# Input, attention output and probabilities through the DMA transpose in chunks 1 to 7, merge sums waited for singly, last tile in halves, order tables anew

## Chip, cores and metric

The kernel runs on the 8 cores of one Trainium2 chip, one launch, one batch element (4096 tokens) per core, without traffic between cores. The metric is the device time of the slowest core in microseconds (us).

## The reference

One residual decoder layer with two parallel branches, cut to what matters here:

```python
h = rms_norm(x, pre_norm_g)
rnn_x, rnn_gate, q, k, v, attn_gate, merge_logits = split(h @ w_in)      # 1024 -> 6656 columns
c = causal_depthwise_conv(rnn_x)                                          # width 4
y_rnn = rg_lru(c)             # r, i = sigmoid(block-diagonal matmuls); h_t = a_t * h_(t-1) + u_t
br_rnn = (y_rnn * silu(rnn_gate)) @ w_rnn_out
y_attn = sliding_window_sink_attention(q, k, v, sinks)    # window 128, 16 heads of 64, 4 kv heads, ALiBi
br_attn = (y_attn * silu(attn_gate)) @ w_attn_out
g_rnn, g_attn = split(sigmoid(merge_logits + b_gate))
out = (g_rnn * br_rnn + g_attn * br_attn) @ w_out
x = x + rms_norm(out, post_norm_g)
```

## The kernel before

A core takes its 4096 tokens in 8 chunks of 512 (NCH = 8, TC = 512). Within a chunk the work is cut into steps named by a phase and a number:

- Fq, Fh, Ft: norm of a 128-token tile of x (Square on ScalarE, reciprocal root on GpSimd, scaling into hb on VectorE), then its transpose into hT (features on partitions).
- K, Q, V, RX, RG, AG, ML: projections of h; RX feeds the convolution (CV, CB), the gates (GA), the square root (RS) and the scan (RY).
- S: a pair of score matmuls into the banks SB; VectorE masks and takes the minimum, ScalarE takes four exponentials into probs. 16 such steps per chunk.
- T: transpose of a step's probabilities, after which VectorE multiplies them with two masks into PT (L927). 16 per chunk.
- PV: probabilities times values, two T steps each, 8 per chunk. YT: transpose of its gated result yg into yga, 8 per chunk.
- MO: both output projections of a merge channel block; VectorE multiplies with the gates, GpSimd adds the two (L1052, mrg). O: output matmul (8 per chunk, a 128-token tile has two halves), OB: norm and residual, LR and ST: load of the residual and store of the result.
- C: cast load of a weight piece from wP into the ring of 8 slots; D: keep of the cast piece in scr; W: reload of a piece from scr. 38 pieces of 512 KB a chunk; C and D run once, in the first chunks.

The order of all this is written out by hand in tables, one per engine, each as a first part (chunk 0 and much of chunk 1, some of 2), a period for chunks 2 to 6 and a last part (`steps`). A "+" or "-" behind a step moves it a chunk on or back. Engines take their work strictly in that order; the waits on semaphores stand in the code of each step. SP's queue holds every hardware DMA: loads, keeps, stores and DMA transposes.

A transpose is done in one of two ways. On TensorE: eight (Ft, L633) or four (T, L563; YT, L592) 128x128 matmuls against the identity into one of six PSUM banks that all tiles share in turn (`ring_tiles`), then an eviction by ScalarE (Ft, YT) or a read by VectorE (T). By DMA: SP issues one DMA_TRANSPOSE from SBUF to SBUF (L427, L437, L448) and nobody evicts. `XBAR` says which chunks take which way, and steps that do not apply are skipped:

```python
XBAR = {"Ft": range(2, 8), "YT": range(2, 7), "T": range(2, 7)}
```

On the DMA way the four exponentials of a step wait for each other (L775). Before the first O of a chunk TensorE waits for all eight merge sums (L616). The norm of an output tile ends with three instructions of one column on GpSimd (L1060 to L1064).

Of the kernel before, what the change touches and what calls it, by code (L numbers as in the profile page):

```python
# [170 lines left out]
def steps(nch, first=FIRST_TENSOR, period=TENSOR, last=LAST_TENSOR):  # L171

    for words, n in [(first, 0)] + [(period, n) for n in range(2, nch - 1)] + [(last, nch - 1)]:
        for word in words:
# [970 lines left out]
```

## Time and profile before

| | |
|---|---|
| runs, median (lowest to highest) | 1275.99 us (1273.75 to 1297.61) |
| profiled execution, its own time | 1283.58 us |
| its span, slowest core (core 6) | 1282.0 us |
| the other cores' spans | 1261.4 to 1276.9 us |
| TensorE busy | 1220.0 us, 95% |
| VectorE busy | 1042.1 us, 81% |
| ScalarE busy | 849.6 us, 66% |
| GpSimd busy | 437.3 us, 34% |
| HBM traffic | 195 GB/s over the span |

The span is what the profile sees from the first to the last instruction of a core. A busy time is the time in which at least one instruction of that engine runs. TensorE overlaps its matmuls, so its price of one is read from start to start. The granted clock is the share of full speed (2.4 GHz) that the chip allowed TensorE in a stretch. The DMA share is the mean busy share of the core's 16 DMA engines.

### The profile page before, as it was taken

The page shows a single profiled execution, that of the slowest core. Times are in us where ns is not written, and L with a number is a line of the kernel's source. Part 1 is how long each engine was busy: PE and PEld are TensorE (multiplying, and loading weights), DVE is VectorE, ACT ScalarE, POOL GpSimd, SP SyncE. Part 2 cuts the span into 40 slices and gives each one's busy share as a digit, 9 for nine tenths or more (in the row PEclk, how much of TensorE's full clock was granted, in tenths as well). Part 3 has the DMA queues.
Part 4 walks back from the last instruction along what each step waited for, and adds up shares of the span by engine and source line. Part 5 has one row for each costly group of instructions (what it writes and reads, how often), then busy time and mean ns, then how long its engine had stood idle before and what let it go on. Part 6 is the DMA issues. An engine that isn't in the chain of part 4 may idle for free.

```text
span 1282.0 us, 31649 instructions; the slowest of 8 cores (1261.4 to 1282.0 us)
## 1 busy us (share of the span) xinstructions
PE 1220.0 (95%) x7660; PEld 684.4 (53%) x7776; DVE 1042.1 (81%) x2608; ACT 849.6 (66%) x2036; POOL 437.3 (34%) x615
## 2 busy tenths in 40 slices
PE   4799999989999999999999999999999999999996
...
GB/s 203 190 197 222 232 152 167 192 180 279 160 233 174 187 245 152 306 152 174 272 186 186 218 200 167 274 177 183 236 183 267 190 153 242 149 149 149 99 345 84
DMA packets 154161, 253.39 MB, mean 198 GB/s; under 512 B 97792, under 2 KB 97920, under 8 KB 153984
## 3 DMA queue, kind: packets, MB, share of 16 engines
q1 hardware_dynamic: 148224, 230.92, 64.2%
...
HBM read 213.05 MB, written 36.70 MB: 195 GB/s over the span
## 4 chain that ended last, share of the span: by engine, by line
PE 78%; DVE 8%; DMA 6%; issue 6%; ACT 1%; SPq 1%; DVEq 0%; POOL 0%; ACTq 0%; POOLq 0%
PE bk L492 54%; PE bk L501 8%; PE bk L621 5%; PE sbk L554 4%; PE bk L582 2%; DMA xt<-x 1%; DMA PT<-probs 1%; PE bk L529 1%; DMA yga<-yg 1%; PE bk L542 1%; DVE Wt L869 1%; DVE hb L834 1%; PE bk L540 1%; PE bk L563 1%; DVE PT L927 1%
## 5 line engine op out<-in xcount | busy, mean ns | idle before, releaser
L492 PE MATMUL bk<-hT,wring 128*128 128x512 bf16 x2600 | 610.7, 387 | 10.9 <-DVE PT L927 2.1
L492 PEld LDWEIGHTS bk<-hT,wring 128*128 128x128 bf16 x2688 | 263.9, 99 | 320.8 <-issue 56.7
L778 ACT ACTIVATE probs<-SC,nm 128x129 bf16<-128x129 f32 x512 | 204.3, 402 | 63.6 <-DVE nm L909 20.6
L842 DVE SCALAR_TENSOR_TENSOR cacc<-xr,pv,cacc 128x512 f32<-128x512 f32 x192 | 150.6, 788 | 14.7 <-DVE cacc L842 0.5
L794 ACT ACTIVATE Mt<-bk,dc 128x512 f32<-128x512 f32 x128 | 85.5, 684 | 109.6 <-PE bk L492 94.7
L1052 POOL TENSOR_TENSOR mrg<-Mt 128x512 bf16<-128x512 f32 x64 | 82.8, 1295 | 214.5 <-DVE Mt L957 199.6
L909 DVE CUSTOM_DVE_ANT_0 SC<-sbk,dmask_sb,dc 128x128 f32<-128x128 f32 x512 | 148.3, 344 | 0.5 <-DVE sbk L905 0.3
L905 DVE COPY_PREDICATED sbk<-selm,sbk 128x256 f32<-128x256 uint8 x256 | 96.6, 421 | 41.1 <-PE sbk L554 38.0
L492 PE MATMUL bk<-yga,wring 128*128 128x512 bf16 x504 | 121.6, 382 | 4.8 <-DMA yga<-yg 2.7
L1032 POOL TENSOR_TENSOR e<-At 128x512 f32<-128x512 f32 x64 | 69.6, 1094 | 161.6 <-ACT At L721 161.6
L621 PE MATMUL bk<-wring,mrg 128*128 128x256 bf16 x1024 | 117.6, 273 | 4.6 <-POOL mrg L1052 2.6
L501 PE MATMUL bk<-wring,hT 128*128 128x256 bf16 x1024 | 121.7, 279 | 0.0
L492 PE MATMUL bk<-ygr,wring 128*128 128x512 bf16 x502 | 120.2, 382 | 0.9 <-DVE ygr L876 0.3
L1037 POOL TENSOR_TENSOR Wt<-Wt,e 128x512 f32<-128x512 f32 x64 | 84.2, 1335 | 99.6 <-ACT e L726 55.6
L957 DVE SCALAR_TENSOR_TENSOR Mt<-Mt,bk 128x512 f32<-128x512 f32 x128 | 83.4, 681 | 38.5 <-PE bk L492 26.3
L621 PEld LDWEIGHTS bk<-wring,mrg 128*128 128x128 bf16 x1024 | 99.2, 98 | 22.1 <-issue 6.3
L501 PEld LDWEIGHTS bk<-wring,hT 128*128 128x128 bf16 x1024 | 101.5, 100 | 16.5 <-issue 1.0
L1025 POOL TENSOR_SCALAR cacc<-xr,pv 128x512 f32<-128x512 f32 x64 | 64.4, 1008 | 108.7 <-DVE Wt L857 95.2
L778 ACT ACTIVATION_READ_ACCUMULATOR probs<-SC,nm 128x1 f32 x512 | 96.7, 189 | 0.0
L554 PE MATMUL sbk<-kbuf,qT 128*128 128x512 bf16 x256 | 80.3, 389 | 9.8 <-ACT kbuf L738 6.3
L492 PEld LDWEIGHTS bk<-yga,wring 128*128 128x128 bf16 x512 | 49.9, 98 | 66.9 <-issue 10.7
L927 DVE TENSOR_TENSOR PT<-PT,tri 128x512 bf16<-128x512 bf16 x160 | 73.3, 512 | 14.6 <-DMA PT<-probs 14.6
...
## 6 DMA issues: line engine op xcount, KB each, us to landing
wring<-scr SPq DMA_DIRECT2D x266, 512.0 KB, 6.4
...
scr<-wring SPq DMA_DIRECT2D x38, 512.0 KB, 10.3
...
PT<-probs SPq DMA_TRANSPOSE x80, 4.6
yga<-yg SPq DMA_TRANSPOSE x40, 4.0
```

The lines of the kernel that those rows point to most:

```text
L492: ins = e.matmul(bank(key)[:], lhsT=ws[:, d, j * 128:(j + 1) * 128], rhs=rhs[:, d, :], start=(d == 0), stop=(d == 7))
L501: ins = e.matmul(bank(("AG", ch, i))[:, k * 256:(k + 1) * 256], lhsT=hT[ch % 2][:, d, t0:t0 + 128], rhs=ws[:, d, :], start=(d == 0), stop= ...
L554: e.matmul(SB[jj][:].rearrange("p (r k) -> p r k", r=2), lhsT=qT[:, 4 * p + 2 * h + jj, b * 128:(b + 1) * 128], rhs=kbuf[p][:, :, b * 128: ...
L621: ins = e.matmul(bank(("O", ch, k))[:, j * 256:(j + 1) * 256], lhsT=mrg[:, m, tt * 128:(tt + 1) * 128], rhs=ws[:, m, :], start=(m == 0), s ...
L778: e.activation(out=P(H)[:, k * w:k * w + 129], in_=SC[s][:, k, :], func=AF.Exp, scale=-1.0, bias=nm[s][:, k:k + 1], accum_out=den[U % 2][: ...
L794: e.activation(out=M(n, k), in_=bank(("ml", ch, 2 * i + k))[:], func=AF.Tanh, scale=0.5, bias=dc[:, DC_HBG + k * 8 + i:DC_HBG + k * 8 + i ...
L842: ins = e.scalar_tensor_tensor(out=cacc[n % 2][:], in0=xr[n % 2][:, k:k + TC], scalar=pv[:, PV_CW + i * 4 + k:PV_CW + i * 4 + k + 1], in1= ...
L905: e.copy_predicated(out=sc[:, :, 0, :], mask=selm[:], data=sc[:, :, 1, :]).then_inc(S["sel"], 1)
L909: e.tensor_tensor_reduce(out=SC[s][:, k, 0:128], in0=SB[k // 2][:, k % 2 * 256:k % 2 * 256 + 128], in1=msk, scale=-SLOPES[head(p, h, k)], ...
L927: ins = e.tensor_tensor(out=PT(U)[:, 8 * kb + 4 * h:8 * kb + 4 * h + 4, :], in0=src, in1=tri[:, kb:kb + 1, :].broadcast_to([128, 4, 128]), ...
L957: e.scalar_tensor_tensor(out=M(n, k), in0=M(n, k), scalar=1.0, in1=bank(("mo", ch, 2 * i + k))[:], op0=ALU.add, op1=ALU.mult).then_inc(fre ...
L1037: e.tensor_tensor(out=W(n), in0=W(n), in1=e2[:, n % 2, :], op=ALU.mult).then_inc(S["u"], 1)
```

## The change

- `XBAR` covers chunks 1 to 7 for all three transposes; only chunk 0 transposes on TensorE.
- `O` on TensorE waits for the merge sums one by one, each ahead of the first matmul that reads it.
- The very last merge sum is computed by VectorE, not by GpSimd.
- The Square of an output tile carries the factor 1/D in its scale; GpSimd adds the epsilon to the first half's sum as soon as it is there, so that two instructions instead of three follow the second half.
- The last 128-token tile gets its residual and its store in two halves of 512 columns.
- All order tables are new, with the same steps in them. Core of the diff (of the tables only what the text speaks of):

```diff
 FIRST_SYNC = """
-    YT0 LX0 LX1 LD2 LD0 YT1 Ft0 Ft1 Ft2 Ft3 LX2 LX3 D0 LX0+ LX1+ T0 D1 D2 D3 LX2+ LX3+ T1 D4 D5 D6 D7 D8 D9 D10 LX0++ D11 W0 D12 T2
+    LX0 LD2 LX1 LX2 LX3 LX0+ T0 T1 T2 LD0 Ft0 Ft1 Ft2 Ft3 YT0 YT1 T3 YT2 LX1+ D0 Ft0+ D1 D2 LX2+ D3 D4 D5 D6 D7 Ft1+ T4 D8 D9 T5 T6
...
+    D19 T10 T11 T0+ T1+ D20 D21 YT7 W0 D22 D23 T2+ T3+ YT0+ T4+ T5+ D24 D25 T12 T6+ D26 D27 D28 T13 T14 T15 W0 W0 W0 T7+ D29 W0 W0
+    T8+ YT1+ YT2+ YT3+ D30 Ft0++ W0 LX2++ Ft1++ D31 LX3++ T9+ T10+ T11+ Ft2++ D32 D33 YT4+ D34 W0 W0 Ft3++ W0 D35 T12+ D36 D37
...
 LAST_SYNC = """
...
+    W0 ST3-- W0 LR3- YT5 YT6 YT7 ST0- W0 W0 W0 W0 W0 ST1- ST2- LR0 LR1 W0 W0 W0 W0 W0 W0 W0 W0 W0 W0 LR2 ST3- LR3 W0 ST0 ST1 ST2
+    ST3
...
 FIRST_TENSOR = """
-    Ft0 Ft1 Ft2 Ft3 K0 K1 Q0 Q1 Q2 Q3 S0 RG0 RX0 S1 RX1 S2 Ft0+ V0 T0 T1 RG1 S3 V1 RX2 S4 GA0 RX3 S5 GA1 PV0 Ft1+ AG0 AG1 AG2 T2 T3
+    Ft0 Ft1 Ft2 Ft3 K0 Q0 Q1 K1 Q2 RX0 RX1 S0 Q3 Ft0+ Ft1+ S1 T0 S2 S3 RG0 S4 V0 V1 RG1 S5 T1 T2 AG0 Ft2+ Ft3+ RX2 RX3 T3 GA0 GA1
...
 FIRST_GPSIMD = """
-    Fq0 C0 Fq1 C1 C2 C3 C4 Fq2 C5 Fq3 Fq0+ Fq1+ LG0 C6 C7 CV0 RX0 RX1 CV1 C8 C9 C10 C11 CV2 GA0 CV3 GA1 RX2 RX3 RS0 Fq2+ Fq3+ C12
+    Fq0 Fq1 C0 C1 C2 Fq2 C3 C4 Fq3 C5 C6 C7 Fq0+ Fq1+ LG0 RX0 C8 RX1 CV0 C9 CV1 CV2 CV3 RX2 RX3 GA0 GA1 C10 C11 C12 C13 C14 C15 C16
...
-XBAR = {"Ft": range(2, 8), "YT": range(2, 7), "T": range(2, 7)}
+XBAR = {"Ft": range(1, 8), "YT": range(1, 8), "T": range(1, 8)}
...
-                    e.wait_ge(S["ob"], N + 1)
-                    e.dma_start(out=out[N * 128:(N + 1) * 128, :], in_=xres[i][:]).then_inc(S["st%d" % i], 16)
+                    for k, (lo, hi) in enumerate(((0, 512), (512, 1024)) if N == 4 * nch - 1 else ((0, 1024),)):
+                        e.wait_ge(S["ob"], N + k + 1)
+                        e.dma_start(out=out[N * 128:(N + 1) * 128, lo:hi], in_=xres[i][:, lo:hi]).then_inc(S["st%d" % i], 16)
...
-                if k == 0:
-                    e.wait_ge(S["mrg"], ch * 8 + 8)
...
+                        if k == 0 and j == 0:
+                            e.wait_ge(S["mrg"], ch * 8 + m + 1)
...
+                    if n == nch * 8 - 1:
+                        wait_read(e, ("mo", ch, 2 * i))
+                        wait_read(e, ("mo", ch, 2 * i + 1))
+                        e.wait_ge(S["mrg"], n)
+                        e.tensor_tensor(out=mrg[:, i, :], in0=M(n, 0), in1=M(n, 1), op=ALU.add).then_inc(S["mrg"], 1)
...
-                    e.wait_ge(S["osq"], 2 * N + 2)
+                    e.wait_ge(S["osq"], 2 * N + 1)
...
-                    e.tensor_tensor(out=s, in0=sso[:, k:k + 1], in1=sso[:, k + 1:k + 2], op=ALU.add).then_inc(S["ssr"], 1)
+                    e.tensor_scalar(out=s, in0=sso[:, k:k + 1], scalar1=4.0 * EPS, scalar2=None, op0=ALU.add).then_inc(S["ssr1"], 1)
+                    e.wait_ge(S["osq"], 2 * N + 2)
+                    e.wait_ge(S["ssr1"], N + 1)
+                    e.tensor_tensor(out=s, in0=s, in1=sso[:, k + 1:k + 2], op=ALU.add).then_inc(S["ssr"], 1)
                     e.wait_ge(S["ssr"], N + 1)
-                    e.tensor_scalar(out=s, in0=s, scalar1=1.0 / D, scalar2=4.0 * EPS, op0=ALU.mult, op1=ALU.add).then_inc(S["ssr1"], 1)
```

## Rows read from the trace of the kernel before

**Rows 1.** Cores: span and mean granted TensorE clock of two cores.
```profile
core 4: 1263.5 us, clock 0.994
...
core 6: 1282.0 us, clock 0.972
```

**Rows 2.** Windows, core 6: stretch, length, busy per engine (count), PEclk, DMA share, GB/s.
```profile
160.00:200.00 40.00, 39.21 (x239) 21.36 (x241) 29.93 (x80) 28.83 (x69) 14.10 (x25) 0.81 0.84 166
...
100.00:346.00 246.00, 236.84 (x1517) 134.39 (x1538) 201.10 (x527) 168.09 (x412) 82.76 (x120) 0.92 0.87 204
...
400.00:1044.00 644.00, 633.88 (x4013) 358.76 (x4072) 571.37 (x1407) 458.69 (x1096) 239.10 (x316) 1.00 0.75 203
1080.00:1200.00 120.00, 116.88 (x766) 65.14 (x777) 100.92 (x252) 79.43 (x198) 36.12 (x46) 1.00 0.44 150
```

**Rows 3.** Timeline of TensorE in a dense stretch: start, duration, instruction, count.
```profile
238.72 1.89 PE L492 MATMUL bk<-yga,wring 128*128 128x512 bf16 x8
240.44 0.38 PE L540 MATMUL bk<-cvb,wga 128*128 128x512 bf16 x1
...
240.88 0.39 PE L563 MATMUL bk<-ident,probs 128*128 128x128 bf16 x4
241.10 0.63 PE L582 MATMUL bk<-vbuf,PT 128*128 128x64 bf16 x16
241.57 0.60 PE L554 MATMUL sbk<-kbuf,qT 128*128 128x512 bf16 x2
```

**Rows 4.** Groups by line and form: busy us, mean ns | idle before, releaser.
```profile
L1052 POOL TENSOR_TENSOR mrg<-Mt 128x512 bf16<-128x512 f32 x64 | 82.8, 1295 | 214.5 <-DVE Mt L957 199.6 <-PE bk L492 14.8
...
L778 ACT ACTIVATION_READ_ACCUMULATOR probs<-SC,nm 128x1 f32 x512 | 96.7, 189 | 0.0
...
L927 DVE TENSOR_TENSOR PT<-PT,tri 128x512 bf16<-128x512 bf16 x160 | 73.3, 512 | 14.6 <-DMA PT<-probs 14.6
...
L966 DVE TENSOR_TENSOR ot<-bk,gpost 128x512 f32<-128x512 f32 x64 | 42.3, 684 | 12.4 <-ACT junk L804 12.0 <-DVE xres L974 0.3
...
L927 DVE TENSOR_TENSOR PT<-bk,tri 128x512 bf16<-128x512 bf16 x96 | 35.2, 415 | 5.8 <-PE bk L563 5.8
```

**Rows 5.** DMA queues: packets, MB, share of 16 engines over the span.
```profile
q1 hardware_dynamic: 148224, 230.92, 64.2%
```

**Rows 6.** Landing: PT in 300-400 us, PT in 400-700, weight pieces in 100-200.
```profile
DMA to landing us min/median/max: 2.4/8.0/11.1
...
DMA to landing us min/median/max: 2.4/4.8/10.0
...
DMA to landing us min/median/max: 3.7/11.5/19.3
```

**Rows 7.** Waits (total us, times, longest): TensorE in 280-400 us, SP in 0-346.
```profile
PE bk L621 <- DVE PT L927: 1.3, 1, 1.3
PE bk L492 <- DVE PT L927: 1.2, 1, 1.2
...
SPq L391 <- DMA wring<-wP: 85.1, 12, 12.9
```

**Rows 8.** Timeline of the end: in brackets idle before and releaser.
```profile
1260.96 14.13 PE L621 MATMUL bk<-wring,mrg 128*128 128x256 bf16 x128 [2.62 <-POOL mrg L1052]
...
1276.19 0.19 POOL L1060 TENSOR_TENSOR sso<-sso 128x1 f32<-128x1 f32 x1 [2.25 <-ACT junk L804]
1276.54 0.19 POOL L1062 TENSOR_SCALAR sso<-sso 128x1 f32<-128x1 f32 x1 [0.16 <-POOL sso L1060]
```

**Rows 9.** Timeline of the start.
```profile
38.17 1.06 ACT L686 ACTIVATE hb<-xt 128x1024 bf16<-128x1024 f32 x1 [4.12 <-DMA xt<-x]
...
42.26 1.01 PE L554 MATMUL sbk<-kbuf,qT 128*128 128x512 bf16 x2 [6.32 <-ACT kbuf L738]
```

**Rows 10.** Windows of TensorE alone: stretch, length, busy (count), PEclk, DMA share, GB/s.
```profile
40.00:44.00 4.00, 1.74 (x5) 0.50 1.02 171
```

More of the change, by code:

```diff
@@ new lines @@
+    AG1 AG2 AG3 PV0 PV1 S6 RX4 T4 YT0 RX5 Q4 Q5 S7 T5 T6 Q6 Ft0++ Q7 T7 S8 Ft1++ GA2 PV2 GA3 ML0 YT1 S9 PV3 YT2 RX6 ML1 S10 RG2 RG3
+    T8 S11 AG4 RX7 S12 AG5 AG6 T9 T10 YT3 GA4 GA5 S13 T11 AG7 PV4 K0+ PV5 K1+ S14 Q0+ RG4 RG5 S15 RX0+ RX1+ Q1+ Q2+ T12 T13 T14 Q3+
+    YT4 AG0+ GA6 Q4+ T15 GA7 PV6 AG1+ YT5 AG2+ PV7 AG3+ YT6 Q5+ S0+ RG6 S1+ RG7 V0+ V1+ RX2+ RX3+ S2+ S3+ GA0+ Q6+ Q7+ RG0+ YT7
+    RG1+ MO0 YT0+ MO1 PV0+ GA1+ S4+ ML2 ML3 S5+ MO2 S6+ MO3 PV1+ RX4+ S7+ MO4 ML4 ML5 PV2+ S8+ GA2+ MO5 GA3+ Ft2++ T0+ T1+ T2+ RX5+
@@ L91 @@
-    PV2 T4 T5 S8 T6 T7 T8 ML5- T9 GA3 S9 Ft1+ RG2 MO4- MO5- S10 RG3 ML6- ML7- YT4 GA4 PV3 S11 RX6 RX7 GA5 MO6- MO7- S12 PV4 AG4 T10
-    T11 RG4 RG5 S13 AG5 AG6 AG7 ML0 GA6 O0- GA7 O1- O2- O3- S14 O4- PV5 O5- O6- S15 Ft2+ Ft3+ T12
+    RG6- O7-- K0 Q0 Q1 Q2 Q3 T13- K1 S0 PV6- RG7- RX0 RX1 S1 ML1- V0 PV7- S2 V1 AG0 YT5- YT6- AG1 AG2 AG3 RX2 S3 MO0- S4 MO1- YT7-
+    GA0 T14- GA1 PV0 T15- T0 T1 RG0 T2 RX3 Ft0+ ML2- T3 MO2- Q4 RX4 Ft1+ RX5 RG1 S5 Q5 Q6 PV1 S6 ML3- Q7 S7 MO3- GA2 YT0 YT1 S8 YT2
+    ML4- ML5- S9 PV2 YT3 T4 GA3 MO4- MO5- S10 RG2 RG3 S11 T5 T6 T7 RX6 T8 T9 PV3 ML6- ML7- GA4 S12 RX7 GA5 MO6- MO7- PV4 AG4 AG5
@@ L93 @@
+    AG6 AG7 T10 T11 S13 RG4 RG5 Ft2+ T12 ML0 O0- GA6 O1- O2- GA7 Ft3+ O3- S14 YT4 O4- O5- PV5 O6- S15
 """.split()
 LAST_TENSOR = """
-    O7-- T13- T14- YT5- RG6- K0 Q0 Q1 PV6- Q2 RG7- RX0 S0 Q3 K1 S1 RX1 ML1- S2 Q4 PV7- V0 T15- V1 T0 S3 T1 AG0 AG1 YT6- Q5 AG2 AG3
-    MO0- T2 T3 RX2 S4 PV0 PV1 ML2- RX3 S5 MO1- RG0 S6 GA0 MO2- GA1 S7 T4 T5 YT7- ML3- YT0 YT1 PV2 RG1 Q6 S8 MO3- Q7 ML4- T6 MO4-
-    ML5- S9 GA2 GA3 T7 RX4 RX5 S10 PV3 T8 MO5- S11 RG2 RG3 T9 T10 YT2 S12 AG4 YT3 AG5 AG6 AG7 ML6- ML7- GA4 GA5 S13 PV4 T11 RX6 RX7
@@ L99 @@
-    S14 MO6- MO7- ML0 PV5 S15 YT4 RG4 RG5 ML1 GA6 T12 T13 O0- O1- O2- O3- GA7 PV6 RG6 T14 O4- T15 O5- RG7 PV7 YT5 YT6 O6- O7- YT7
-    ML2 MO0 MO1 MO2 MO3 ML3 ML4 MO4 ML5 MO5 MO6 ML6 ML7 MO7 O0 O1 O2 O3 O4 O5 O6 O7
+    RG6- O7-- K0 Q0 Q1 Q2 Q3 S0 RG7- K1 RX0 RX1 S1 ML1- PV6- PV7- S2 AG0 AG1 AG2 AG3 Q4 V0 V1 S3 T13- T14- MO0- GA0 GA1 RX2 RX3
+    YT5- YT6- YT7- T15- YT0 YT1 YT2 T0 PV0 T1 T2 Q5 S4 MO1- S5 YT3 ML2- MO2- PV1 S6 ML3- S7 Q6 T3 RG0 RG1 T4 ML4- T5 T6 Q7 S8 PV2
+    MO3- MO4- MO5- S9 YT4 T7 ML5- GA2 RX4 GA3 PV3 RX5 YT5 T8 S10 T9 AG4 AG5 S11 AG6 AG7 RX6 RG2 S12 RG3 ML6- ML7- GA4 GA5 PV4 S13
@@ L101 @@
+    MO6- RX7 S14 MO7- S15 PV5 RG4 RG5 ML0 O0- T10 O1- T11 ML1 T12 O2- O3- GA6 GA7 T13 T14 O4- PV6 PV7 RG6 RG7 T15 O5- O6- O7- ML2
+    MO0 MO1 MO2 ML3 MO3 MO4 ML4 ML5 MO5 MO6 ML6 ML7 MO7 O0 YT6 YT7 O1 O2 O3 O4 O5 O6 O7
 """.split()
 FIRST_SCALAR = """
-    Fq0 Fq1 Ft0 Fq2 Fq3 Ft1 Ft2 Ft3 Fq0+ Fq1+ Q0 Q1 Q2 K0 K1 Q3 RG0 RX0 RX1 S0 S1 S2 Ft0+ RG1 Fq2+ V0 CB0 S3 CB1 RX2 GA0 V1 RX3 GA1
-    Ft1+ AG0 AG1 S4 AG2 S5 AG3 RS0 CB2 RX4 RX5 CB3 YT0 Fq3+ S6 Q4 Q5 S7 Q6 Q7 GA2 GA3 S8 ML0 ML1 YT1 S9 Ft2+ RS1 RG2 RG3 RX6 Ft3+
@@ L126 @@
+    O1 O2 O3 O4 O5 O6 O7
 """.split()
 FIRST_VECTOR = """
[L129 to L132 removed]
@@ L142 @@
+    AG4 PV4 CV7 S13 AG5 AG6 AG7 RG4 RG5 Fh2+ T10 RY4 O0- Fh3+ RY5
 """.split()
 LAST_VECTOR = """
[L145 to L148 removed]
```

111 lines of the change are left out of this document (51 added, 60 removed).

## The prediction, made before the changed kernel ran

> **What bounds the kernel.** I read the cores first [rows 1]: the profiled execution ends with core 6 at 1282.0 us and a mean granted clock of 0.972, where core 4 needs 1263.5 us at 0.994, in the same program. The windows [rows 2] say where core 6 loses it: its clock is 0.81 from 160 to 200 us and 1.00 in the middle. That is no property of the tables, and I carry it as a spread. The same view gives the bound: between 400 and 1044 us TensorE is busy 633.88 of 644 us, VectorE 571.37 (89%), ScalarE 458.69 (71%). So TensorE sets the pace and VectorE is next; what is worth something is work that leaves TensorE's queue, or a gap in it.
>
> The timeline of a dense stretch gives prices at full clock [rows 3], from start to start: eight 128x512 matmuls (half a merge step or one projection tile) 1.72 us, a gate pair 0.44, four transposes 0.22, a PV tile of 16 small matmuls 0.47. A score pair is two of the 128x512 matmuls, 0.43.
>
> **The change part by part.**
> *Transposes off TensorE.* XBAR gains chunk 1 for Ft, and chunks 1 and 7 for YT and T. Removed are 4 Ft tiles of eight transposes, 32 T and 16 YT tiles of four. At 0.22 us for four, chunk 1 gives 4 x 0.44 + 24 x 0.22 = 7.0 us and chunk 7 gives 24 x 0.22 = 5.3. All of it lies on the engine that bounds. Some of chunk 1's falls where core 6 has 0.81, so I add 0.6: 12.9 us. ScalarE loses its evictions of those tiles, but the four exponentials of a score step now wait for each other: each keeps its accumulator read, 0.189 us [rows 4], to itself instead of under the next. At 3 per step and 32 steps that is 18 us on an engine with 29% free; where TensorE waits for it directly it would be 0.6 us a step. I take 0. VectorE's mask multiply goes from 415 to a mean of 512 ns [rows 4]: 64 x 0.1 = 6 us over two chunks, in VectorE's free 11%. I take 0 again; without that cover it is the 6 us (rival C). TensorE's ring of PSUM banks has 52 tiles fewer to hand round, which costs nothing.
>
> *What the DMAs get.* 52 more transposes on SP's queue, 28 of them in chunk 1. Their price is not a row, but two rows bound it. From 1080 to 1200 us, where few transposes run, a share of 0.44 of 120 us, 52.8 us, moved 18.0 MB [rows 2], that is 1.54 us for one 0.524 MB transfer. The hardware queue took 64.2% of the span, 823 us [rows 5]; 396 plain transfers of that size (266 reloads, 38 keeps, 92 of x and out, by the code) account for 610, and 213 remain for 144 transposes, 168 units of 128 KB: 1.27 us a unit, an estimate. From 100 to 346 us the share is 0.87, 214 of 246 us. Some 24 of chunk 1's 32 units fall there: 30 us more, a share of 0.99. That is the weak place of the change. Landing times [rows 6]: weight transfers there take 11.5 us at the median and 19.3 at most; the first transposes of probabilities, between 300 and 400 us, land after 8.0 us (11.1 at most), those of the middle after 4.8. With those 8 transposes TensorE waited 1.3 and 1.2 us for PT [rows 7]. Bounds for chunk 1: 0, since in the middle a late T costs nearly nothing, and 32 us, 8 PV tiles late by 4 us each (rival A). Nearest is the row of 280 to 400 us: 2.5 us for 8 transposes, 5 for 16. I take 4, because the new TENSOR order leaves them room: from the score pair that completes a PV tile's input to that tile I count, by the prices of rows 3, 23.8 us for PV0 of chunk 1, then 29.9, 20.4, 22.5 and 22 for the next four. The middle chunks of before live with 19.1 (S5 to PV2).
>
> The Trainium skill (VectorE: DVE Perf Modes, Rules for kernel authors) says to transpose a 128x128 block on TensorE if PSUM will do as destination, and with the DMA's crossbar otherwise. By that rule the change goes backwards. The trace agrees on latency (0.22 us in rows 3 against 4.8 in rows 6) but here TensorE is the full engine. What the rule would make of the time is rival A, 1291 us.
>
> The Trainium skill (Advanced Engine Details and Errata, X-Bar Transpose) has DMA transposes as fast as regular DMAs, at 350 to 400 GB/s. By that page the 4.2 MB of chunk 1 would be an estimated 11 to 12 us of DMA time where I have 41; the trace does not agree with it here.
>
> *Chunk 7.* 24 transposes more where the share is 0.44: 30 us into much room. PV7 stands 13.9 us ahead of the half of MO0 that reads yga, against a landing of 4.8. Price 0. In the new LAST_SYNC eleven weight loads come behind ST1 and ST2 of chunk 6, and ST2 waits for VectorE's OB2 behind MO2. TensorE then has ML3, MO3 and MO4 loaded, 6 x 1.72 = 10.3 us; the next piece is asked for some 4 us later, behind a store and two loads, and four transfers at 1.54 are 6.2 us more: about 10.2. Price 0 to 2 us, I take 0.
>
> *Last merge sum, last tile.* TensorE stood 2.62 us at O0 behind POOL's last sum [rows 8], which takes 1.295 us; VectorE's two-input instruction on this shape takes 0.684 [rows 4]. So the sum is there 0.5 to 0.6 us sooner, and the first seven of O0's matmuls, 0.11 us each, no longer wait: 0.8 more. In the other chunks the sums are done long before O0: 0. At the very end the chain on POOL loses one instruction, 0.35 us from start to start [rows 8]; OB in halves lets one half be stored while the other is computed, so the last transfer is half as long, 0.5 us of 1.54 x 1/2. Together 2.2 us. The Square's new scale is free.
>
> *The start.* TensorE stood 6.32 us before 42.26 for kbuf, because ScalarE's evictions of Q and K stood behind two Squares that waited for xt, the second 4.12 us [rows 9]; their loads had been issued behind D0. In the stretch 40 to 44 us that followed, core 6's granted clock was 0.50, which is 1.2 GHz, after the engine had stood [rows 10]. In the new table both loads leave before D0: 6.3 us and some 1.3 of slow clock go. Against it: C0 leaves POOL behind Fq1 instead of Fq0, about 4 us later, into DMAs that are full (1.02 in rows 10), of which I charge 1.6; and S1, S2 and S3 now follow each other with little between, each needing VectorE to have read the one before, which I charge with 4, inside the 0 to 6.3 that would give the whole gap back. Net 2 us gained; bounds 7.6 gained and 3 lost.
>
> *All other reordering.* The middle chunks do the same work, and TensorE's idle time there is 10 of 644 us, so that is the most they can give. I take 0, with 5 either way.
>
> Sum, against the profiled execution (1283.6 us, of it 1.6 outside the span): -12.9 - 2.2 - 2 + 4 = -13 us, 1270.5. The median of the runs, 1276.0, is 7.6 lower than the profiled one, which a shorter stretch at 0.81 would explain. Forecast: 1276 - 13 = 1263 us.
>
> **Rivals.**
> A, slower than before: chunk 1's transposes queue behind keeps and casts. For it: SP stood 85.1 us for cast loads to land, in 12 waits of up to 12.9 us [rows 7], and in the new table T and YT of chunk 1 stand between D20 and D37; VectorE takes its work in order, so a late T holds masks and evictions too. Against it: 20 us or more of room in TensorE's order. Price: 4 us at each of 8 PV tiles, 32 instead of my 4: 1291 us. The change turns into a loss once a PV tile is late by more than 2.1 us. Chance 0.12.
> B, start and order pay in full: 7.6 us at the start, all 10 of the middle, no contention: -12.9 - 2.2 - 7.6 - 10 = -33, 1243 us. For it: the gap is plain in rows 9. Against it: VectorE at 89%, and tables of the same kind. Chance 0.13.
> C, TensorE's freed time turns into waits for VectorE, which is at 89% and gets 6 us more: of the 13 only 4 remain, 1272 us. Chance 0.15.
> Forecast: 0.60, its own range 1254 to 1271 us.
>
> **Numbers.** Range 1248 to 1283: the forecast, C, the lesser half of A and the lesser part of B. 2% is about what a measurement of this kernel can tell from no change: below 1250.5 lies most of B, 0.10; above 1301.5 only an A of 5.5 us per PV tile, 0.03; the rest is 0.87.
>
> **What would show it.** Right: 224 fewer matmuls, and no transpose on TensorE after chunk 0; TensorE's waits for PT in chunk 1 below 6 us in sum; no gap of 6 us before 45 us; about 1.3 us at the last O0. Wrong: VectorE waiting over 3 us at a time for PT between 150 and 350 us; TensorE waiting for a weight piece at ML4 of the last chunk; over 5 us of waits for score pairs in the first 60 us. A stretch at 0.81 of another length moves the time by up to 17 us, about the difference of cores 4 and 6, without any of these.

## The result

| | kernel before | changed kernel |
|---|---|---|
| runs of the comparison, lowest | 1273.75 us | 1281.16 us |
| ratio to the kernel before, 95% interval | | 1.011 [1.006, 1.016] |
| again, beside other variants, 12 runs | | 0.997 [0.993, 1.001] |
| a third time, 12 runs | | 1.004 [1.002, 1.006] |
| mean over all cores, second and third set | 1268.0, 1266.6 us | 1267.4, 1270.8 us |
| the same, cores with a clock above 0.98 alone | 1265.4, 1266.6 us | 1267.4, 1270.8 us |
| profiled execution, its own time | 1283.58 us | 1285.55 us |
| its span, mean over the 8 cores | 1269.2 us | 1276.0 us |

The forecast was 1% faster. The change is no gain: 1% slower in its comparison, 0.3% faster (with 1 inside the interval) and 0.4% slower in two later sets of runs. The kernel before ran at two levels in some sets, near 1272 and near 1285 us (the upper one with two cores or more at a mean clock of 0.97; 15 of its 26 executions in the second set, none of the changed kernel's 11), so a ratio depends on how many of each a set held, and beside ratios I give means over cores. Over the cores above 0.98 alone the changed kernel is slower in the second set too, by 2.0 us, and by 4.2 us in the third.

The cores of the changed kernel, the view of rows 1:

```profile
core 1: 1284.0 us, clock 0.987
...
core 3: 1268.7 us, clock 0.990
core 4: 1282.4 us, clock 0.988
```

No core shows the 0.972 of core 6 in rows 1, and yet five of eight are slower than 1272 us. The windows of rows 2, now on core 1:

```profile
160.00:200.00 40.00, 36.71 (x201) 18.08 (x200) 34.92 (x90) 28.45 (x63) 18.60 (x27) 1.00 1.03 171
100.00:346.00 246.00, 222.88 (x1423) 123.28 (x1420) 205.99 (x527) 165.54 (x398) 85.99 (x118) 0.97 0.96 211
400.00:1044.00 644.00, 631.16 (x4008) 354.73 (x4007) 569.62 (x1386) 456.66 (x1074) 234.53 (x308) 1.00 0.78 206
1080.00:1200.00 120.00, 117.13 (x720) 63.24 (x718) 105.07 (x277) 82.50 (x212) 35.89 (x41) 1.00 0.69 196
```

From 100 to 346 us the DMA share went from 0.87 to 0.96, a little under the 0.99 that the prediction worked out. TensorE's busy time there fell by 14 us [rows 2], but core 6 had a granted clock of 0.92 in that stretch. On core 3, at 1.00 in the kernel before, the share went from 0.85 to 0.93, and TensorE was busy for 228.2 us instead of 234.7. The middle is nearly as before. The first lines of the page and its queue line:

```profile
PE 1200.6 (94%) x7552; PEld 665.5 (52%) x7552; DVE 1060.3 (83%) x2610; ACT 850.0 (66%) x2016; POOL 449.4 (35%) x614
...
q1 hardware_dynamic: 178704, 238.26, 68.5%
```

TensorE is busy 19.4 us less than core 6 was before, which had run part of its work at 0.81; on core 3 it is busy 6.6 us less (1197.7 against 1204.3) in a span 3.6 us longer. The hardware queue's 68.5% of 1284 us is 880 us against 823 [rows 5]: 57 us for 56 units of 128 KB, 1.0 us a unit where I had put 1.27.

**Where the time went.** I take the start of a step's first matmul and subtract the prices [rows 3] of all TensorE steps ahead of it (a 128x512 matmul at 0.216 us). What is left is TensorE's loss up to there. Mean over the 8 cores of the profiled execution, us:

```
loss up to        K of     O0 of    O0 of    O0 of    MO0 of   O0 of    span
                  chunk 1  chunk 0  chunk 1  chunk 6  chunk 7  chunk 7
before            48.2     58.7     61.4     73.5     74.1     77.1     1269.2
  cores 0 to 5    47.9     55.1     57.9     70.1     70.7     73.7     1265.8
changed           47.1     70.6     77.2     92.1     95.1     96.3     1276.0
changed, again    46.3     68.1     70.7     83.8     86.7     87.6     1267.2
changed, third    47.6     68.5     71.7     85.9     89.1     90.2     1269.9
```

The work itself is 12.3 us less, as worked out in the prediction. Against it, between the first K of chunk 1 (about 130 us) and the first O of chunk 0 (about 280 us) the changed kernel loses 21 to 24 us. The kernel before loses 7.2 there on cores 0 to 5, and 19.2 on cores 6 and 7, whose granted clock was 0.81 from 160 to 200 us. No core of the changed kernel has such a stretch, so cores 0 to 5 are the measure: 14 to 16 us more. Up to 4 us go by O0 of chunk 1, 1 to 3 more by chunk 6, 2.4 by MO0 of chunk 7, and 1.8 to 2.1 come back by the last O0. The three spans are 10, 1 and 4 us longer than the 1265.8 of cores 0 to 5.

What TensorE waits for from 130 to 285 us, the view of waits (total us, times, longest) of core 3, first before, then changed:

```profile
PE sbk L554 <- DVE nm L909: 1.3, 2, 1.1
```

```profile
PE sbk L556 <- DVE nm L911: 11.4, 10, 5.0
PE bk L584 <- DVE PT L929: 1.2, 1, 1.2
```

TensorE's waits for PT, which I had feared, are 1.2 us (0.9 to 2.8 us over the eight cores). The 11.4 are for score banks: a score pair waits until VectorE has read the one before. The longest of these waits, 4.96 us at S13, core 3 of the changed kernel, first VectorE:

```profile
261.46 0.69 DVE L859 SCALAR_TENSOR_TENSOR Wt<-Wt,cacc 128x512 f32<-128x512 f32 x1 [2.77 <-ACT Wt L720]
263.32 0.69 DVE L859 SCALAR_TENSOR_TENSOR Wt<-Wt,cacc 128x512 f32<-128x512 f32 x1 [1.17 <-ACT Wt L720]
263.92 0.75 DVE L907 COPY_PREDICATED sbk<-selm,sbk 128x256 f32<-128x256 uint8 x2
...
266.23 0.82 DVE L907 COPY_PREDICATED sbk<-selm,sbk 128x256 f32<-128x256 uint8 x2 [0.45 <-ACT probs L780]
```

VectorE's table has GA4 and GA5 ahead of S12. It stands for ScalarE's gate results of both, and only behind them, at 263.92, does it read S12's scores, which TensorE had written from 259.81 on. ScalarE's timeline:

```profile
250.51 0.60 ACT L702 ACTIVATE xr<-bk 128x512 f32<-128x512 f32 x1 [5.50 <-PE bk L494]
251.00 0.40 ACT L780 ACTIVATE probs<-SC,nm 128x129 bf16<-128x129 f32 x1
251.29 0.19 ACT L780 ACTIVATION_READ_ACCUMULATOR probs<-SC,nm 128x1 f32 x1
251.58 0.41 ACT L780 ACTIVATE probs<-SC,nm 128x129 bf16<-128x129 f32 x1
...
255.30 1.13 ACT L708 ACTIVATE cvb<-cacc 128x512 bf16<-128x512 f32 x2
256.34 2.40 ACT L796 ACTIVATE Mt<-bk,dc 128x512 f32<-128x512 f32 x4
...
263.75 0.46 ACT L780 ACTIVATE probs<-SC,nm 128x129 bf16<-128x129 f32 x1
```

TensorE, with S12, S13, S14 and the first half of MO6, and the window 270 to 274 us of it (clock and DMA share behind the count):

```profile
259.81 0.59 PE L556 MATMUL sbk<-kbuf,qT 128*128 128x512 bf16 x2
265.36 1.15 PE L556 MATMUL sbk<-kbuf,qT 128*128 128x512 bf16 x2 [4.96 <-DVE nm L911]
267.73 1.13 PE L556 MATMUL sbk<-kbuf,qT 128*128 128x512 bf16 x2 [1.22 <-DVE nm L911]
...
270.41 3.60 PE L494 MATMUL bk<-ygr,wring 128*128 128x512 bf16 x8
```

```profile
270.00:274.00 4.00, 4.00 (x21) 0.50 1.01 168
```

ScalarE stands 5.50 us for RX6, then has two score steps and 8.4 us of evictions and gate work in a row. The exponentials of S11 come only at 263.75, but they hold VectorE up by 0.45 us at S13 and no more. Behind the stand the granted clock is 0.50 from 264 to 274 us, the level of 1.2 GHz, and the eight matmuls from 270.41 take 3.40 us to the next one's start where 1.72 is the price at full clock. From S12 to MO7 the loss on core 3 rises by 10.2 us in this execution, of which 6.9 us are standing and the rest goes with the slow clock, and by 9.3 and 10.0 in the two others. That is about half of what chunk 1 loses.

Within a step the exponentials start 0.58 us apart. In the kernel before, in the same chunk, 0.39:

```profile
238.38 0.42 ACT L778 ACTIVATE probs<-SC,nm 128x129 bf16<-128x129 f32 x1
238.68 0.21 ACT L778 ACTIVATION_READ_ACCUMULATOR probs<-SC,nm 128x1 f32 x1
238.77 0.41 ACT L778 ACTIVATE probs<-SC,nm 128x129 bf16<-128x129 f32 x1
```

Three such waits in each of the two score steps make 1.1 us of ScalarE's delay, an estimate. On cores 0, 1, 4 and 5 a reload also came late at 310 us, by 3.1 to 4.7 us, in core 1's waits of TensorE from 280 to 400 us:

```profile
PE bk L494 <- DMA wring<-scr: 4.2, 1, 4.2
```

**Start and end.** TensorE's timeline of the start (core 4, answering to rows 9) has no stand for kbuf any more, but new ones for scores, 4.9 to 5.1 us in sum in the first 60 us on every core:

```profile
36.51 0.59 PE L556 MATMUL sbk<-kbuf,qT 128*128 128x512 bf16 x2
36.95 1.89 PE L494 MATMUL bk<-hT,wring 128*128 128x512 bf16 x8
40.15 0.59 PE L556 MATMUL sbk<-kbuf,qT 128*128 128x512 bf16 x2 [1.31 <-ACT qT L746]
...
46.37 1.13 PE L556 MATMUL sbk<-kbuf,qT 128*128 128x512 bf16 x2 [2.99 <-DVE nm L911]
```

The end, answering to rows 8, and the wait ahead of ML4 of the last chunk, both core 1:

```profile
1238.23 7.07 PE L494 MATMUL bk<-hT,wring 128*128 128x512 bf16 x32 [1.89 <-DMA wring<-scr]
...
1263.61 0.69 DVE L965 TENSOR_TENSOR mrg<-Mt 128x512 bf16<-128x512 f32 x1 [0.17 <-DVE Mt L959]
1264.44 13.42 PE L623 MATMUL bk<-wring,mrg 128*128 128x256 bf16 x121 [1.11 <-DVE mrg L965]
...
1278.97 0.19 POOL L1071 TENSOR_TENSOR sso<-sso 128x1 f32<-128x1 f32 x1 [0.92 <-ACT junk L806]
```

### The profile page after: what moved, and what is told of

Its sections match the earlier page's. It is cut to its first block, busy times and chain, and to the rows that moved or that the text cites. A ratio compares the mean times of both kernels' runs of the same rounds, so it can differ in the third digit from the quotient of the medians.

```text
span 1284.0 us, 31489 instructions; the slowest of 8 cores (1268.7 to 1284.0 us)
## 1 busy us (share of the span) xinstructions
PE 1200.6 (94%) x7552; PEld 665.5 (52%) x7552; DVE 1060.3 (83%) x2610; ACT 850.0 (66%) x2016; POOL 449.4 (35%) x614
## 3 DMA queue, kind: packets, MB, share of 16 engines
q1 hardware_dynamic: 178704, 238.26, 68.5%
## 4 chain that ended last, share of the span: by engine, by line
PE 71%; DVE 10%; issue 7%; DMA 6%; ACT 3%; SPq 2%; POOL 1%; DVEq 1%; ACTq 0%; POOLq 0%
PE bk L494 50%; PE bk L623 6%; PE bk L503 6%; DMA wring<-scr 4%; PE sbk L556 3%; DVE PT L929 2%; PE bk L584 2%; PE bk L531 2%; DVE cacc L844 1%; DVE Wt L871 1%; PE bk L542 1%; PE bk L544 1%; ACT probs L780 1%; DMA wring<-wP 1%; SPq L449 1%
## 5 line engine op out<-in xcount | busy, mean ns | idle before, releaser
L844 DVE SCALAR_TENSOR_TENSOR cacc<-xr,pv,cacc 128x512 f32<-128x512 f32 x192 | 148.4, 780 | 20.9 <-POOL xr L1023 5.3
L1040 POOL TENSOR_TENSOR e<-At 128x512 f32<-128x512 f32 x64 | 73.6, 1157 | 128.3 <-ACT At L723 127.9
L1060 POOL TENSOR_TENSOR mrg<-Mt 128x512 bf16<-128x512 f32 x63 | 91.3, 1459 | 77.0 <-DVE Mt L959 76.9
L503 PE MATMUL bk<-wring,hT 128*128 128x256 bf16 x1024 | 115.7, 273 | 1.3 <-DVE TG L864 1.1
L929 DVE TENSOR_TENSOR PT<-PT,tri 128x512 bf16<-128x512 bf16 x224 | 104.5, 512 | 8.3 <-DMA PT<-probs 8.2
L1033 POOL TENSOR_SCALAR cacc<-xr,pv 128x512 f32<-128x512 f32 x64 | 55.8, 874 | 155.4 <-DVE Wt L859 124.2
L871 DVE TENSOR_TENSOR_SCAN Wt<-At,hstate,Wt 128x512 f32<-128x512 f32 x64 | 83.2, 1299 | 1.6 <-POOL Wt L1045 1.6
```

What stands on the lines that cost most here:

```text
L503: ins = e.matmul(bank(("AG", ch, i))[:, k * 256:(k + 1) * 256], lhsT=hT[ch % 2][:, d, t0:t0 + 128], rhs=ws[:, d, :], start=(d == 0), stop= ...
L844: ins = e.scalar_tensor_tensor(out=cacc[n % 2][:], in0=xr[n % 2][:, k:k + TC], scalar=pv[:, PV_CW + i * 4 + k:PV_CW + i * 4 + k + 1], in1= ...
L871: e.tensor_tensor_scan(out=W(n), data0=A(n), data1=W(n), initial=hstate[:, i:i + 1], op0=ALU.mult, op1=ALU.add).then_inc(S["y"], 1)
L929: ins = e.tensor_tensor(out=PT(U)[:, 8 * kb + 4 * h:8 * kb + 4 * h + 4, :], in0=src, in1=tri[:, kb:kb + 1, :].broadcast_to([128, 4, 128]), ...
L1060: e.tensor_tensor(out=mrg[:, i, :], in0=M(n, 0), in1=M(n, 1), op=ALU.add).then_inc(S["mrg"], 1)
```

## The experiments

Ratios are to the kernel before in the same set of runs, with the 95% interval; "mean" is the mean over cores against that of the kernel before, in us, and in parentheses stands the same over the cores with a clock above 0.98 alone (runs 2 and 4 have hardly any).

**1. The code edits alone.** Tables and `XBAR` of the kernel before, all code edits of the change.

```diff
-XBAR = {"Ft": range(1, 8), "YT": range(1, 8), "T": range(1, 8)}
+XBAR = {"Ft": range(2, 8), "YT": range(2, 7), "T": range(2, 7)}
 (all 15 tables as before)
```

> The kernel before with only the small edits of the change: merge sums waited for singly, the last sum on VectorE, two instead of three instructions behind the second half, the last tile in halves; tables and XBAR as before. The prediction's sum says 2.2 us faster, all of it after the last MO. The rival, that single waits shift work in the middle chunks, says the first matmul of the output step moves against before in chunks 1 to 6 by more than 1 us.

Measured 0.999 [0.995, 1.003], mean -2.2 (-2.4). Up to O0 of chunk 6 its loss, 69.5 us, is that of cores 0 to 5 of the kernel before within 1 us, so the rival of shifted work isn't seen. Between O0 of chunk 6 and O0 of chunk 7 the loss is 0.6 us, where it was 3.6: the wait for the last sum fell from 2.62 [rows 8] to 1.1 us, and the matmuls that don't need it run earlier. The edits are good for 2 to 3 us.

**2. Chunk 1 by DMA in the old compute order, SP's first table from the change.**

```diff
 FIRST_SYNC = (table of the changed kernel)
-XBAR = {"Ft": range(2, 8), "YT": range(2, 7), "T": range(2, 7)}
+XBAR = {"Ft": range(1, 8), "YT": range(1, 7), "T": range(1, 7)}
```

> The kernel before with XBAR from chunk 1 for all three transposes (chunk 7 as before) and SP's first table of the changed kernel; all other tables as before. Theory O (the new order of the engines in the first part costs the time, the transposes themselves pay): 7.0 us of TensorE work gone and 2 to 4 us of waits back, 3 to 5 us faster than before. Theory D (the DMAs are full in chunk 1, whatever the order): the share goes to about 1.0 between 200 and 346 us and TensorE loses 10 us or more there, 5 to 10 us slower than before.

Measured 1.045 [1.039, 1.050], mean +47, far above both theories.

**3. Chunk 7 by DMA in the old compute order, SP's last table from the change.**

```diff
 LAST_SYNC = (table of the changed kernel)
-XBAR = {"Ft": range(2, 8), "YT": range(2, 7), "T": range(2, 7)}
+XBAR = {"Ft": range(2, 8), "YT": range(2, 8), "T": range(2, 8)}
```

> The kernel before with T and YT of chunk 7 through the DMA too, and SP's last table of the changed kernel; chunk 1 and all other tables as before. The prediction's step says 5.3 us faster, since the DMAs have room there. The rival: the eleven late weight loads of the new last table cost 1 to 3 us, or the serial exponentials do, so that 2 us or less remain.

Measured 1.021 [1.018, 1.025], mean +27 (+28), neither theory's number.

**4. The whole change with the compute tables of before.** Only SP's first and last table, `XBAR` and the code edits are the change's.

> The whole change but for the order: XBAR from chunk 1 to 7 for all, the small edits, SP's first and last tables of the changed kernel, and every other table as before. Theory O: about the sum of the other three, 9 to 12 us faster than before. Theory D: as slow as the changed kernel, 5 to 13 us slower than before.

Measured 1.064 [1.059, 1.070], mean +70, neither theory's number. Runs 2 to 4 say that transposes by DMA are dear wherever the orders don't fit one another, but not which order: SP's table was made for another compute order in all three. The next three runs part that.

**5. SP's first table of the change alone**, with the kernel before otherwise untouched.

> The kernel before, transposes as before, with only SP's first table exchanged for that of the changed kernel. With this table and chunk 1's transposes by DMA the ratio was 1.0445. Theory order-mismatch: the table alone costs most of it, 1.025 to 1.045. Theory transposes (no room, or full DMAs): the table alone costs little, 0.998 to 1.010.

Measured 1.005 [1.002, 1.009], mean +9 (+10). So of the 47 us of run 2 the table alone makes 9; the rest needs the transposes in it.

**6. Chunk 1 by DMA, SP's table matched.** The compute order of before; in SP's table each transpose of chunk 1 stands where its input is ready in that order:

```diff
 FIRST_SYNC = """
-... T10 T11 W0 W0 W0 W0 D20 D21 D22 D23 YT4 YT5 YT6 YT7 D24 D25 D26 YT0+ YT1+ D27 D28 ...
+... T10 T11 W0 W0 W0 T0+ T1+ W0 D20 D21 D22 D23 YT4 YT5 YT6 YT7 T2+ D24 YT0+ D25 T3+ D26 T4+ D27 T5+ D28 ...
```

> The compute tables of the kernel before, the transposes of chunk 1 by DMA, and SP's first table rewritten by hand so that each of these transposes stands where its input is ready in the old order. TensorE is rid of 7.0 us. Theory order-mismatch (the run with SP's table of the changed kernel lost 4.4% because that table was made for another compute order): the loss nearly goes, ratio to the kernel before 0.995 to 1.003. Theory full DMAs (28 more transposes between 110 and 350 us cost by their traffic, whatever the order): +15 to +25 us against -7, ratio 1.006 to 1.014. Theory no room (the old TensorE and VectorE order leaves no room for the landing of a transpose): 1.025 or more, with VectorE waiting for PT 5 us and more at a time.

Measured 1.010 [1.006, 1.014], mean +11 (+11). Matching SP's order saves 36 of the 47 us, and the rest is still no gain: 7.0 us of TensorE's work are gone and 18 us of waits have come. The largest on core 3, TensorE's timeline:

```profile
181.71 0.38 PE L539 MATMUL bk<-cvb,wgx 128*128 128x512 bf16 x1
192.62 0.59 PE L537 MATMUL bk<-cvb,wga 128*128 128x512 bf16 x1 [10.53 <-DVE TG L859]
```

VectorE stood 8.7 us ahead of it for PT, with TensorE's PSUM tiles behind it in its order. SP's timeline says why:

```profile
174.38 7.68 SPq L414 DMA_DIRECT2D scr<-wring  x4
183.30 6.01 SPq L445 DMA_TRANSPOSE PT<-probs  x1
189.40 1.00 SPq L414 DMA_DIRECT2D scr<-wring  x1
```

Four keeps hold the queue for 7.68 us, and the transpose of S2 then takes 6.01 us to be issued at all. This is rival A's mechanism, in the old order.

**7. Chunk 7 by DMA, SP's table matched** in the same way.

> The kernel before with only T and YT of chunk 7 by DMA and SP's last table rewritten by hand for the old compute order. TensorE is rid of 5.3 us and the DMAs have room there (share 0.44). Theory order-mismatch: the 2.1% that the run with the changed kernel's last table lost goes, ratio 0.994 to 0.999. Theory no room in the compute order: 1.010 or more, with TensorE waiting for PT or yga in the last 200 us by over 10 us in sum.

Measured 1.002 [0.999, 1.005], mean +0.3 (+1.7), between the two theories. TensorE does 5.3 us less and nothing comes of it: from O0 of chunk 1 to O0 of chunk 6 the loss is 18.5 us, against 12.1 before. The share of the DMA engines from 1044 to 1200 us was 0.62, so it is not full engines. Core 3 there:

```profile
PE bk L580 <- DVE PT L925: 4.5, 2, 3.3
PE bk L490 <- DVE TG L860: 2.7, 2, 2.5
```

In the kernel before, the same core has no wait for PT there and 1.8 us for TG. So free engines alone don't make the switch pay. That the old order has too little room for the trip fits these waits; it is not separated from the exponentials' wait for each other, which came with it.

**8. A score step moved out of the bunch** at 266 us, in the changed kernel.

```diff
 FIRST_TENSOR: -RG4+ RG5+ GA4+ GA5+ S12+ S13+     +S12+ RG4+ RG5+ GA4+ GA5+ S13+
 FIRST_VECTOR: -GA4+ GA5+ S12+ S13+               +S12+ GA4+ GA5+ S13+
 FIRST_SCALAR: -RX7+ RG4+ RG5+ GA4+ YT2+ GA5+ S11+ +RX7+ S11+ RG4+ RG5+ GA4+ YT2+ GA5+
```

> The changed kernel, with S12 of chunk 1 moved ahead of RG4 on TensorE and ahead of GA4 on VectorE, and S11 moved right behind RX7 on ScalarE. In the changed kernel TensorE stands at S13, S14 and PV4 of chunk 1 for about 8 us near 266 us, behind scores that come bunched. Theory bunching: 4 to 8 us of it go, ratio to the kernel before 1.011 less 0.003 to 0.006, so 1.005 to 1.008. Theory feeding (the stretch is bound by DMA landings, and the stall moves to the next wait): 1.009 to 1.013.

Measured 1.004 [1.001, 1.007], mean +6 (+7.5), where the changed kernel has 1.004 and +4 in its third set: no gain. On core 3 the wait only moved a step on, to S14 and PV4. S13 is now the score step behind GA4 and GA5 in VectorE's table, and VectorE stood 4.22 and 0.81 us for ScalarE's gate results ahead of it, which bears out the reading above:

```profile
269.70 1.13 PE L538 MATMUL sbk<-kbuf,qT 128*128 128x512 bf16 x2 [4.64 <-DVE nm L893]
274.22 1.01 PE L566 MATMUL bk<-vbuf,PT 128*128 128x64 bf16 x16 [3.39 <-DVE TG L846]
```

**9. The last loads.** Run 8, with four reloads ahead of two stores in SP's last part.

```diff
-ST0- W0 W0 W0 W0 W0 ST1- ST2- LR0 LR1 W0 W0 W0 W0 ...
+ST0- W0 W0 W0 W0 W0 W0 W0 W0 W0 ST1- ST2- LR0 LR1 ...
```

> The changed kernel with the score step moved (ratio 1.0042) and, in SP's last part, four reloads moved ahead of the stores ST1 and ST2 and the loads LR0 and LR1. In the changed kernel TensorE stands 1.6 to 1.9 us at ML4 of the last chunk for a weight piece. Theory late load: that wait goes, 2 us, ratio 1.002 to 1.003. Rival: the tile of the residual or the store comes late instead, 1.004 to 1.006.

Measured 1.000 [0.996, 1.005], mean +5 (+7). The wait of 1.9 us at ML4 is gone on core 1, and from MO0 to O0 of chunk 7 the loss, in the mean over cores, fell from 1.0 us in run 8 to nothing. Up to MO0 it stayed at 3.0.

**10 to 15. Plain copies in place of the transposes.** Same bytes, same place, same position in SP's queue; the data isn't transposed there.

```diff
-e.dma_start_transpose(out=PT(U)[:, 8 + 4 * h:12 + 4 * h, :], in_=P(H)[:, 0:512])
+e.dma_start(out=PT(U)[:, 8 + 4 * h:12 + 4 * h, :], in_=P(H)[:, 0:512].rearrange("p (a b) -> p a b", a=4))
```

All 28 of chunk 1 in the changed kernel:

> The changed kernel with each DMA transpose of chunk 1 (T, YT, Ft) replaced by a plain DMA copy of the same bytes to the same place; what is left out is the transposition itself, in chunk 1. Position in SP's queue, sizes and all waits stay. Theory price of the transposes (each holds SP's queue 1.2 to 6 us and fills the 16 engines with small packets when they are full, so loads and keeps behind it come late): 8 to 15 us come back, ratio to the kernel before 0.998 to 1.005. Theory order (the new tables lose the time between 110 and 320 us by themselves: bunched scores, a late reload): within 4 us of the changed kernel, 1.008 to 1.014.

Measured 0.996 [0.992, 1.001], mean 0.0 (+1.9). Against the 1274.4 us of the comparison its mean of 1267.4 us read as 7 us per core for the transposes. That reading fell, as the next set shows. The same in run 6:

> The same replacement by plain copies in the kernel with the compute order of before and SP's table matched to it (ratio 1.0103 with real transposes); the transposition is left out in chunk 1. Theory price of the transposes: 0.994 to 1.001. Theory no room (a trip through any DMA, landing after 4 us and more, is too long where VectorE's order has the mask multiply right behind the score step): 1.006 to 1.012.

Measured 1.003 [0.999, 1.008], mean +5 (+6), between the two theories, against +11 with real transposes on the same chip but in another set. In the old order the transposes as such cost 5 to 6 us, and the trip by DMA 12 to 13 (5 or 6 and the 7.0 of work that is gone).

The changed kernel once more:

> The changed kernel itself, unaltered, beside the variants of this call on the same chip, since its 1.011 came from three comparisons only. Both theories: 1.008 to 1.014. A value near 1.004 would mean that the price found by the plain copies (1.011 against 0.996) was in part a difference between sets of runs.

Measured 0.997 [0.993, 1.001], mean -0.6 (+2.0): neither theory's number. Then in the same set only T of chunk 1 plain, and only chunk 7 plain:

> The changed kernel with only the 16 transposes of probabilities of chunk 1 as plain copies of the same size (their transposition is left out), those of the input and of the attention output real. Theory T (VectorE waits for them, so they are the price): nearly all of the gain of the full replacement, within 3 us of it. Theory traffic (each transpose costs the shared engines by its size, T is 16 of 28 units and 16 of 28 transposes): about half of the gain, 3 to 5 us per core in the mean over cores of a full 7 us.

> The changed kernel with the transposes of chunk 7 (24, none of the input is left there but four) as plain copies, those of chunk 1 real; what is left out is the transposition in chunk 7. There the DMA engines have room (share 0.44 before, about 0.6 with them). Theory full engines (a transpose costs where the engines are full): nothing comes back, within 1.5 us of the changed kernel. Theory price per transpose (each costs by its hold of SP's queue, wherever it stands): 4 to 7 us come back, as in chunk 1.

Measured 0.997 [0.993, 1.000], mean -1.7 (+0.9), and 0.996 [0.992, 0.999], mean -0.1 (+2.5). Beside the unaltered kernel's -0.6 that is 1.1 us and none. So both kernels of the first pair once more, in one set:

> The changed kernel, unaltered, once more, now in one set of runs with the kernel in which chunk 1's transposes are plain copies. Its ratio was 1.011 in the first set (three comparisons) and 0.997 in the second. If the first was a matter of that chip or of few runs: mean over cores near 1267 us, 1273 to 1277 us in time. If the second was the odd one: near 1274 us, 1281 to 1286 us.

> The changed kernel with all 28 transposes of chunk 1 as plain copies (the transposition is left out there), beside the unaltered one. Theory price of the transposes: mean over cores 5 us and more below that of the changed kernel of this set. Theory no price (the difference of 7 us seen before lay between sets of runs; plain T alone gave 1.1 us on one chip): within 2 us.

Measured 1.004 [1.002, 1.006], mean +4.2, and 1.002 [1.000, 1.004], mean +2.3. In the new order, 28 real transposes cost about 2 us more than plain copies, and the intervals touch. The loss from K of chunk 1 to O0 of chunk 0 was 20.9 us with them and 20.5 without, against 7.2 on cores 0 to 5 of the kernel before. The landings say the same; issues from 160 to 350 us on core 3 (size, median us to landing), the changed kernel and the one with plain copies:

```profile
PT<-probs SPq DMA_TRANSPOSE x20, 5.1
```

```profile
PT<-probs SPq DMA_DIRECT2D x16, 128.0 KB, 5.5
```

In the new order what costs is the trip or what comes with it, the new tables among it, and not the transposing.

**16. The start mended in the old order**, with the code edits.

```diff
 FIRST_SYNC:   -LX2 LX3 D0 LX0+ LX1+                +LX2 LX3 LX0+ LX1+ D0
 FIRST_SCALAR: -Fq0+ Fq1+ Q0 Q1 Q2 K0 K1 Q3         +Q0 Q1 Q2 K0 K1 Q3 Fq0+ Fq1+
 FIRST_GPSIMD: -Fq3 Fq0+ Fq1+ LG0 C6 C7             +Fq3 LG0 C6 C7 Fq0+ Fq1+
```

> The kernel before with the small code edits of the change (singly waited merge sums, last tile in halves) and three moves at the start: the loads of x for chunk 1 ahead of the first keep, the two Squares of chunk 1 behind the evictions of Q and K on ScalarE, and their reciprocal roots behind two more casts on GpSimd. TensorE's stand of 6 to 8 us for kbuf before 42 us should go. Theory start pays (the gap is worth its length): 5 to 8 us, ratio 0.991 to 0.995. Theory given back (the stretch up to 100 us is fed by cast loads through full DMAs, so TensorE arrives earlier at a later wait): 0.997 to 1.000.

Measured 0.988 [0.983, 0.993], 1265.7 us at the median, mean -9.9 (-7.7): faster than both kernels. The kernel before's executions in this set with all cores above 0.98 have 1271.7 us at the median, 6.0 more. TensorE's timeline, core 4, where it had stood 8.2 us:

```profile
23.70 11.06 PE L481 MATMUL bk<-hT,wring 128*128 128x512 bf16 x45
35.04 0.59 PE L543 MATMUL sbk<-kbuf,qT 128*128 128x512 bf16 x2 [0.28 <-ACT kbuf L727]
...
42.36 0.38 PE L543 MATMUL sbk<-kbuf,qT 128*128 128x512 bf16 x1 [2.13 <-DVE nm L898]
```

**17. The start alone**, without the code edits.

> The kernel before with only the three moves at the start, without the code edits at the end. The two together gave 0.988. Theory start pays: 0.991 to 0.995, mean over cores 5 to 7 us below that of the kernel before. Theory end pays (the singly waited sums are most of it): 0.997 to 1.000.

Measured 0.990 [0.984, 0.996], mean -7.6 (-5.0). Three small moves at the start are worth 5 us, the whole change none. By K of chunk 1 the loss is 5 us below that of cores 0 to 5 before, and the gain is kept to the end. With all runs by the same measure of loss:

```
loss up to             K of     O0 of    O0 of    O0 of    O0 of    span
                       chunk 1  chunk 0  chunk 1  chunk 6  chunk 7
code edits             47.6     55.3     58.0     69.5     70.1     1262.1
SP's first table only  57.8     66.7     68.9     84.2     87.8     1280.1
chunk 1, unmatched     69.4     108.3    112.6    122.7    126.1    1311.7
chunk 1, matched       49.0     75.4     79.3     89.3     92.6     1277.6
  the same, plain      48.7     70.9     73.9     84.0     87.3     1272.5
chunk 7, matched       47.5     55.3     57.7     76.2     80.8     1267.4
changed, chunk 1 plain 46.7     67.2     71.6     87.5     91.5     1271.1
start and code edits   42.6     50.0     52.5     65.0     65.6     1257.6
```

In the two rows of chunk 1, matched and plain, cores 0 and 1 were at a clock of 0.97; without them the loss between the first two columns is 24.5 and 20.1 us.

## Why the prediction was wrong

The work taken off TensorE was right, and a step beside it missed. By the loss up to each point, changed kernel against cores 0 to 5 of the kernel before, the three profiled executions in turn:

- *Transposes off TensorE, -12.9.* 224 matmuls fewer (7552 against 7776), 12.3 us by the prices of rows 3. Right.
- *Chunk 1, +4 for late transposes.* This is the step that failed: +16, +15 and +14 us up to O0 of chunk 0, and up to 4 more by O0 of chunk 1. The DMA share (0.99 forecast, 0.96 and 0.93 on cores 1 and 3) and TensorE's waits for PT (under 6 us, as I had said) were right. What I measured the room by was wrong. I counted TensorE's work between the last score pair and its PV tile, 20 us and more. The short room was elsewhere: from one score step to the next, where VectorE has gate steps in between that wait for ScalarE. The slow clock behind such a stand, which I had priced at the start and nowhere else, made it dearer. The exponentials' wait for each other is in the prediction, as 18 us of ScalarE and "where TensorE waits for it directly it would be 0.6 us a step", and I took 0 because ScalarE has 29% free. It measured 0.57 us a step (three times 0.58 less 0.39), 1.1 us of the delay ahead of the longest wait by the estimate above. Which part of the 14 to 16 us is the slower step and which is the order of the tables stays open: the new tables with TensorE's transposes in chunk 1 were not run, nor the DMA way without the exponentials' wait for each other. What is shown is that it isn't the transposing (2 us of it), and that with the old order the same switch costs 12 to 13 us with plain copies too.
- *Rival A*, the transposes behind keeps and casts, is what happened in the old compute order (run 6 shows it on core 3). The new one has it in small: VectorE waited for PT over 3 us at a time on five of eight cores (3.6 to 4.5 us), which I had named as a sign of being wrong, but TensorE's own waits for PT come to 0.9 to 2.8 us. So its 4 us at each of 8 PV tiles was too high, and its sign was right mostly for another reason.
- *Rival C*, waits for VectorE, names the engine that released the score pairs, but VectorE was not short of time there: it stood 2.77 and 1.17 us for ScalarE. Its price doesn't add up either: 6 us off 13 leave 7, not 4.
- *Start, -2, bounds -7.6 to +3.* By K of chunk 1 it was -0.8, -1.6 and -0.3, near enough in size. The loss was 2.7 us lower at 50 us, 1.5 at 65, and by 95 us it was given back; my sign of over 5 us of waits for score pairs in the first 60 us was just reached (4.9 to 5.1). In the old order the mended start keeps 5.0 us, so the new tables lost most of it. The full 7.6 of rival B it doesn't reach.
- *Middle, 0.* From O0 of chunk 1 to the first K of chunk 7 (loss 66.7 us on cores 0 to 5, then 90.9, 82.8 and 84.8) +4.8, +3.2 and +4.3 us, inside my 5 but a loss each time; 2.2 of it come back by O0 of chunk 6.
- *Chunk 7, "price 0 to 2, I take 0".* From O0 of chunk 6 to MO0 of chunk 7 the loss is 2.9 to 3.2 us against 0.6, as much as had come back just before, so from the first K of chunk 7 to MO0 nothing is lost. Behind it 1.0 is the piece for ML4, named as the place that would show it wrong; it went with the loads moved (run 9). That is inside my bounds. That DMAs with room make the switch free was wrong in general: in the old order it cost 6 us (run 7).
- *Last sum and last tile, -2.2.* The code edits alone give 2.9 us from MO0 to O0 of chunk 7 (0.1 against 3.0) and 2.2 in the mean over cores. Right.

The sum then, in the mean of the three executions, is -12.3 (work), -0.9 (start), +14.9 and +1.3 (chunk 1 up to O0 of chunks 0 and 1), +1.9 (up to O0 of chunk 6), +2.4 (up to MO0 of chunk 7), -1.9 (up to the last O0, the late piece in it), -0.3 (behind it): +5 us, by execution +1 to +10, where I had -13. The 11 us by which chunk 1 was mis-sized are most of that difference.

Runs 6 and 7 bear on the rule that I had weighed. In the old order the way through TensorE was at least as good in both chunks (+11 and +0.3 us by DMA); in the new order the two ways were not compared. The Trainium skill (VectorE: DVE Perf Modes, Rules for kernel authors) prefers TensorE for a 128x128 block where PSUM will do as destination; these runs agree, though TensorE is the full engine. That the Trainium skill (Advanced Engine Details and Errata, X-Bar Transpose) has DMA transposes as fast as regular DMAs the runs bear out for the landing in the changed kernel (5.1 against 5.5 us), but not for the old order, where plain copies gave 5 to 6 us back, nor for the time on the 16 engines: 1.0 us for 128 KB, where a plain transfer of 512 KB took 1.54. The prediction's estimate from that page's rates, 11 to 12 us for chunk 1, comes out as 10.5 to 12.
